# A decoder layer on eight cores: output weight taken column block by column block, and three late loads put in another order

### What does this kernel compute?

```python
merged = sigmoid(zf) * (fox @ w_br_fox) + sigmoid(zg) * (gla @ w_br_gla)
x = layer_norm(ALPHA * x + merged @ w_o, ln1_g, ln1_b)
# experts
q = (xt @ wq).reshape(T, PEER_HEADS, 2, PEER_HALF)
s = einsum('thpc,hpnc->thpn', q, subkeys)      # scores against the sub-keys
top_s, top_i = top_k(s, 16)                    # both halves, then 16 best of the 256 pairs
best_s, pos = top_k(top_s[..., 0, :, None] + top_s[..., 1, None, :], 16)
out = einsum('chk,chkd->cd', gelu(einsum('cd,chkd->chk', x, u_tab[idx])) * softmax(best_s), v_tab[idx])
x = layer_norm(ALPHA * x + out, ln2_g, ln2_b)
```

### What does the change do?

The pieces of `wo` come in the order block 0 upper, block 0 lower, block 1 upper, and so on; so each block is complete after two pieces, and its fold (the sum of its two partial products with the scaled own rows, and the statistics of the norm) is hung behind its own chunk. In the queue, the own rows and the norm's columns wait only for the last product with keys and values; the sub-keys, with the wait for the last product with the attention's values, are issued behind the last weight piece.

```diff
-BY_HALVES = ("bf", "wo")
+BY_HALVES = ("bf",)
...
-    "wo2": "wo_fold0 wo_fold1", "wo3": "wo_fold2 wo_fold3 x10", "wq1": "peer_scores0 x1_rows0",
+    "wo0": "wo_fold0", "wo1": "wo_fold1", "wo2": "wo_fold2", "wo3": "wo_fold3 x10", "wq1": "peer_scores0 x1_rows0",
...
                 if n == 2 * AT["wq", 1] + 1:
 
                     sp.wait_ge(S["piece_used"], KV_END)
-                    sp.wait_ge(S["pv_full"], PAIRS)
-                    sp.dma_start(sk[:, :, :], subkeys).then_inc(S["sk_loaded"], 16)
                     for dst, src in ((XN[:, :], x_own), (ln_cols[:, :, :], ln1_cols)):
                         sp.dma_start(dst, src).then_inc(S["late_loaded"], 16)
                 if n == PIECES - 1:
 
+                    sp.wait_ge(S["pv_full"], PAIRS)
+                    sp.dma_start(sk[:, :, :], subkeys).then_inc(S["sk_loaded"], 16)
                     sp.wait_ge(S["piece_used"], max(m for m in range(PIECES) if SLOT_KB[PLACE[m]] in (0, 4)) + 1)
```

### What does the profiler show before the change?

The page is one execution under the profiler, slowest core; times in us unless marked ns, Lnnn a source line. Parts: engine busy times, 40 slices in busy tenths (PEclk is TensorE's granted clock), DMA queues, the critical chain, the costliest instruction groups (busy, mean ns, idle before and its releaser), DMA issues.

```text
span 446.6 us, 5840 instructions; the slowest of 8 cores (440.0 to 446.6 us)
## 1 busy us (share of the span) xinstructions
PE 335.9 (75%) x2280; PEld 213.0 (48%) x2280; DVE 214.1 (48%) x490; ACT 115.6 (26%) x205; POOL 81.2 (18%) x99
## 2 busy tenths in 40 slices
PE   7999999999999999999887285264753444545443
PEld 3776788977887697697464241011211111111110
DVE  2625596231522432312535099999744444434462
ACT  3628741324723645302231032111000000000001
POOL 5000000000000000000007402172852343434100
PEclk9999999999999999999989566685965686686768
DMA  6999568882799999399978999999999999999992
GB/s 186 344 336 307 169 204 229 275 287 98 201 334 340 340 314 340 118 275 338 319 268 236 332 343 340 345 316 343 337 340 339 340 342 343 318 340 332 347 317 91
DMA packets 28991, 130.23 MB, mean 292 GB/s; under 512 B 3586, under 2 KB 3906, under 8 KB 21156
## 3 DMA queue, kind: packets, MB, share of 16 engines
q0 software_dynamic: 9792, 67.11, 44.6%
q1 hardware_dynamic: 17412, 59.89, 41.3%
q10 hardware_dynamic: 1760, 2.85, 2.8%
HBM read 129.55 MB, written 0.29 MB: 291 GB/s over the span
## 4 chain that ended last, share of the span: by engine, by line
PE 49%; DMA 28%; DVE 11%; issue 5%; another core or an unknown queue 3%; POOL 1%; ACT 1%; SPq 1%; POOLq 0%; DVEq 0%; ACTq 0%
DMA gathered<-in_uv_tab,expert 17%; PE bank L816 12%; PE bank L867 11%; PE bank L848 10%; DMA gathered<-in_uv_tab,row_of_u_and_v 6%; PE bank L1117 3%; PE bank L883 3%; PE bank L960 3%; DMA piece_raw<-in_w_pieces 3%; DMA ln_gain_bias_cols<-in_ln_cols 2%; DVE u_products L1443 2%; PE bank L833 1%; PE bank L985 1%; PE bank L892 1%
## 5 line engine op out<-in xcount | busy, mean ns | idle before, releaser
L1117 PE MATMUL bank<-gathered,select 128*64 128x512 f32 x256 | 84.4, 821 | 86.9 <-DVE select L1454 86.7
L548 POOL DMA_INDIRECT gathered<-in_uv_tab,expert x60 | 66.2, 1104 | 321.2 <-DVE expert L1384 225.4
L1443 DVE CUSTOM_DVE_ANT_0 u_products<-gathered,x_rows 128x1024 f32<-128x1024 f32 x64 | 77.0, 1225 | 59.6 <-DMA gathered<-in_uv_tab,expert 58.2
L1117 PEld LDWEIGHTS bank<-gathered,select 128*64 128x64 f32 x256 | 23.0, 188 | 149.0 <-DVE select L1454 100.9
L1130 DVE TENSOR_TENSOR piece_lo<-piece_raw,piece_hi 128x1024 fp32r<-128x1024 f32 x19 | 22.7, 1222 | 38.1 <-ACT piece_hi L569 38.1
L784 ACT ACTIVATE coefficients<-u_dots 128x4 f32<-128x4 f32 x16 | 3.3, 205 | 141.7 <-DVE u_dots L1443 141.7
L848 PE MATMUL bank<-piece_hi,xT_hi 128*128 128x256 f32 x128 | 36.6, 286 | 0.0
L848 PE MATMUL bank<-piece_lo,xT_hi 128*128 128x256 f32 x128 | 36.2, 283 | 0.0
L848 PE MATMUL bank<-piece_hi,xT_lo 128*128 128x256 f32 x128 | 36.2, 283 | 0.0
L867 PE MATMUL bank<-piece_raw,x_ownT 128*64 128x256 f32 x288 | 33.1, 381 | 0.0
L816 PE MATMUL bank<-xT_hi,piece_hi 128*128 128x512 f32 x80 | 31.8, 397 | 0.0
(11 more groups left out here) (252 smaller groups left out, 456.3 us busy)
## 6 DMA issues: line engine op xcount, KB each, us to landing
piece_raw<-in_w_pieces SPq DMA_DIRECT2D x103, 512.0 KB, 12.9
x_rows_raw<-in_x_rows SPq DMA_DIRECT2D x1, 2048.0 KB, 19.5
c_rows<-c_scratch ACTq DMA_DIRECT2D x16, 128.0 KB, 9.1
xT_raw<-in_xT SPq DMA_DIRECT2D x3, 512.0 KB, 10.4
subkeysT<-in_subkeys SPq DMA_DIRECT2D x1, 1024.0 KB, 10.1
gathered<-in_uv_tab,expert POOLq DMA_INDIRECT x60, 26.8
xT_raw<-in_xT SPq DMA_DIRECT2D x2, 256.0 KB, 7.1
piece_raw<-in_w_pieces ACTq DMA_DIRECT2D x2, 256.0 KB, 7.3
```

The costliest lines, as they stand in the source:

```text
L548: pool.indirect_dma_start(out=tiles[n % TILES][:, :], out_offset=None, in_=uv_tab, in_offset=bass.IndirectOffsetOnAxis(ap=place, axis=0)). ...
L1117: mm = pe.matmul(PS[0][half * OWN:(half + 1) * OWN, :], sel[b % 2][:, k - first, :], tiles[n % TILES][:, D + half * HALF:D + (half + 1) * ...
L1443: dve.tensor_tensor_reduce(out=u_junk[n % 2][:, :], in0=tiles[n % TILES][:, 0:D], in1=X1[:, :], scale=1.0, scalar=0.0, op0=ALU.mult, op1=A ...
```

### What were the times without the change?

| what | before |
|---|---|
| median of 3 runs | 448.49 us (447.87 to 467.69) |
| profiled execution, time and span of its slowest core | 448.35 us, 446.6 us |
| busy share: TensorE, VectorE, ScalarE, GpSimd | 75%, 48%, 26%, 18% |
| HBM traffic over the span | 291 GB/s, 129.55 MB read |
| bytes moved by the gathers' queue | 67.11 MB |
| DMA share and rate, 214 to 220 us | 1.01, 342 GB/s |
| DMA share and rate, 234 to 236 us | 0.00, 0 GB/s |
| products of `wo`, from first to last start | 211.4 to 218.1 us |
| first gather issued | 234.21 us |
| last gathered half landed | 439.37 us |

### Faster or slower?

Slower: a run takes 0.60% more time than it did.

| what | after |
|---|---|
| median | 451.65 us (before 448.69 us in the same comparison) |
| ratio to before | 1.0060, 95% interval 1.0043 to 1.0078 |
| profiled execution, time and span of its slowest core | 451.65 us, 449.9 us (core 7) |
| busy share of TensorE | 77% |
| products of `wo`, first to last start | 212.7 to 219.4 us |

The change made the kernel slower by 0.6%, about 2.7 us. That lies within the 2% that was forecast as likeliest, but a change of 0.2 us had been the forecast. Against the forecast range, 446.0 to 451.5 us, the result is at the very edge: the median of 451.65 us lies 0.15 us above it, while the measured ratio on the 448.49 us from which the forecast started gives 451.2 us, just inside. The reason lies in a stretch of 10 us.

What follows compares the result with a forecast made beforehand. From the first gather on, the gathers' traffic was taken to bound the kernel, so the first gather's start counts. 448.49 + 0.4 (first gather later) - 0.2 (queue fed better) gave 448.7 us, range 446.0 to 451.5.

Steps and rivals of the forecast that it cites:

- The first gather sets the end: From the first gather on, the gathers' traffic bounds the kernel: 67 MB at about 340 GB/s, 234.2 to 439.4 us.
- The small loads (own rows of x, the norm's columns) land early enough: In SyncE's queue: issued some 3 us earlier, landing about 4 us earlier, near 212.5 instead of 216.34 us.
- keep pace with the products, which wins 1.3 us: Last fold begins soon after 218.4 us, products with the query weight near 222.5 instead of 223.88 us, 1.3 us earlier.
- The sub-keys land near 231.5 us and TensorE waits 1.6 us: Ahead of the scores: last behind 13.9 MB of loads; the wait eats the 1.3 us, first gather moves by +0.4 us.
- forecast moment of need: Ahead of the first gather: the scores against the sub-keys would be wanted near 229.9 us.
- The scores (the products with the sub-keys) are wanted near 229.9 us: After the products with the query weight, begun near 222.5 us; the scores had begun at 231.16 us before.
- a queue fed a little better: A term of the forecast sum for the load queue: 0.2 us taken off the kernel's time.
- The prediction's strongest way to slower: Sub-keys behind the whole backlog land at 234 to 236 us, scores and gathers start 4 us later: 452.5 us; no chance given.

### Why the prediction held within 2% and failed in its sum

The prediction forecast 448.7 us, a change of +0.2 us, with a range up to 451.5 us; measured were 451.65 us, or +0.6% (interval 0.43% to 0.78%), some 2.7 us: 0.15 us beyond the range as a time, and just inside it as a ratio (451.2 us). The main cause of the loss is the place of the sub-keys, the 1 MB that the first scores of the experts need, in the queue. As the queue's last large transfer they landed at 228.7 to 234.7 us, and on all eight cores the first scores began within 0.1 us of that landing. With the whole change and only the sub-keys put ahead of the last twelve weight pieces the kernel took 446.37 us, 0.9967 of before (0.9948 to 0.9986); with them put ahead of the last four pieces it took 445.91 us, 0.9940 of before; and with the loads moved but the output weight still used by halves it lost as much as with the whole change, 451.36 us or 1.0075. The kernel before took 448.13 us beside these.

Point by point:

- **The first gather sets the end: right.** It moved from 234.2 to 238.3 us on the slowest core, and the first to the last gather took 179.4 us before and 178.9 us after.
- **The small loads (own rows of x, the norm's columns) land early enough and the folds (each sums the products of one block of the output weight) keep pace with the products, which wins 1.3 us: right in size.** The columns landed at 214.2 us on core 7, not near 212.5 as forecast, but still ahead of the first fold at 214.7. From the first product with the output weight to the first with the query weight it was 12.3 us before on seven of eight cores and 11.0 to 11.1 us after on all. The reason given was only half right. The prediction took the norm's columns for what held the folds, from core 7, where they landed 5.0 us after the first product. On core 0 they landed 3.7 us after it, and the first fold still began only 4.6 us after it, when the first block's second piece had been used; on all cores but core 7 that first fold began 4.6 to 4.7 us after the first product, while the columns had landed anywhere from 1.6 to 4.6 us after it. With the block order alone and the loads as before, the kernel took 446.84 us, 0.9974 of before (0.9948 to 1.0000); a gain of about 1.2 us, though at the edge of what can be told from none.
- **The sub-keys land near 231.5 us and TensorE waits 1.6 us: the step that failed.** On the slowest core they landed at 234.7 us, 3.2 us later than forecast, and the chain shows a wait of 5.37 us. Of the 3.2 us, 1.3 were there before anything that the change touches: core 7 began its products with the output weight at 212.7 instead of 211.4 us, and SyncE the run of twelve pieces ahead of the moved loads at 180.28 instead of 179.00 us. About one more is a misreading. The landing was taken for the moment at which the DMA rate fell off, near 231.6 us before; but the last weight piece of the kernel before, issued at 216.3 us, landed 16.3 us later, at 232.6 us. The lines are those of the last two pieces, and the shorter landing is that of the last:

```profile
L491 SPq DMA_DIRECT2D piece_raw<-in_w_pieces x2: 1059/2178/3296, 213.0 to 216.3; - x2
...
DMA to landing us min/median/max: 16.3/17.4/18.4
```

  The rest, 0.8 us, is a longer tail: after the change the rate fell from 430 GB/s at 230 us to 188 at 232, 57 at 233 and 8 GB/s at 234 us, and only then was the transfer whole. That the order of the loads hardly moves the end of the queue held: the last weight piece had landed at 229.4 to 233.4 us from core to core, and on cores 1 to 5 the sub-keys, now last, landed within 0.2 us of that; on core 0 they landed 1.7 us earlier, and on cores 6 and 7 1.7 and 2.1 us later, where the products with the output weight also began 2.1 and 1.3 us later. So the landing of the last piece, read in the kernel before, was the better forecast: on core 7 it gives 232.6 us, 2.7 us behind the forecast moment of need, and already a loss.
- **The scores (the products with the sub-keys) are wanted near 229.9 us: nearly right, by luck.** TensorE was ready at 229.4 us, because a start 1.3 us late and a second gain of 1.6 us nearly cancelled. The prediction took the 7.3 us from the first product with the query weight to the scores as fixed. In the kernel before they took 5.7 us on three cores and 7.2 to 7.4 us on five, among them the slowest. The granted clock shows why. Core 7 before, then after (window; length; busy us and count of each engine; clock; DMA share; GB/s):

```profile
224.00:226.00 2.00, 2.00 (x11) 1.19 (x12) 0.83 (x4) 0.63 (x3) 0.00 (x0) 0.64 1.09 348
226.00:228.00 2.00, 2.00 (x12) 1.18 (x10) 0.00 (x0) 0.38 (x1) 0.00 (x0) 0.51 0.94 311
```

```profile
224.00:226.00 2.00, 2.00 (x19) 1.79 (x19) 0.72 (x3) 0.51 (x2) 0.00 (x0) 1.00 1.02 342
226.00:228.00 2.00, 2.00 (x24) 1.35 (x20) 0.00 (x0) 0.38 (x1) 0.00 (x0) 1.00 0.98 338
```

Before, TensorE had waited 1.5 us for the norm on this core (1.3 us on the others), and on five cores the granted clock then fell to its lower level, 1.2 GHz, under the query products: the chain of core 7 has 23 of them in 4.62 us, and 22 in 2.95 us after the change. After it the folds end sooner, that wait is gone, and from 218 to 228 us the clock stays at 2.4 GHz on all eight cores. This is a second gain, of 1.6 us, which the prediction did not have; it too was swallowed by the wait for the sub-keys. The Trainium skill, "TensorE: Matmul & The Clock Gate", in its part on the HAM clock gate, says that this gate is throttled by default and that activity is what releases it. By that, a closed gap can pay beyond its own length, and the rows agree: a gap of 1.3 to 1.5 us was followed by the lower level on five cores, at a cost of 1.6 us more. The profiled executions of all six kernels bear it out: of 18 waits of 1.1 us or more for this norm 11 were followed by the lower clock under the query products, and of 30 cores on which it was 0.9 us or less, or none, not one was.

On core 7 the parts give the whole: 1.3 us late from the start, less 1.4 for the folds, less 1.6 for the clock, plus 5.3 for the sub-keys is +3.6 us at the scores (231.2 to 234.8). The clock, fallen to 0.50 in the wait, added 0.5 us from the scores to the first gather (3.0 us before, 3.5 after; on cores 0 and 4, where it was still 1.00, it stayed at 3.0), and the gathers themselves took 0.5 us less. The 0.2 us that the forecast took off for a queue fed a little better are not shown by any run.

The prediction's strongest way to slower, that the sub-keys land at 234 to 236 us on the slowest core and the kernel takes 452.5 us, is in the main what happened. It was told as the tail of the range, though nothing in the profile made it unlikely: the sub-keys were moved behind all the traffic, with a need near 229.9 us and a landing near 231.5 us by its own sum.

What makes the tail is not settled by a run here. The Trainium skill, "DMA: Bandwidth & Descriptors", in its section on why a DMA increments its semaphore by 16 and not by 1, says that one transfer runs on up to 16 DMA engines that finish independently, and that only the full count means that all its data has landed. By that the landing follows the slowest engine and not the mean rate; the trace agrees so far that the mean DMA share of the 16 engines fell through 0.78, 0.45 and 0.14 before the landing, but no view here tells one engine from another.

### What carries over to other kernels?

When loads change places in one full queue, write down for each the moment at which it is wanted and the moment at which it lands, the second from issue and landing and not from the rate at which the queue drains. What goes last must be what is wanted last; here the weight pieces behind the sub-keys were wanted only after the scores, and four of them put behind were enough. Read such moments on every core: what holds the slowest core in one execution may hold few others.

### What did the runs show of the hardware?

- A gap of 1.3 to 1.5 us in TensorE's work ahead of the query products was followed by the lower clock on five of eight cores, and not on the other three (all three with 1.3 us), in the same program and execution. That cost about 1.6 us on each of the five. Over the profiled executions of all six kernels it was 11 of 18 such gaps (1.1 to 2.4 us), and none of the 30 others, where it was 0.9 us or less or there was none.
- The time from issue to landing of the 1 MB load differed with what was queued ahead of it: 6.4 to 10.1 us behind a queue that had just paused for 10 us (the kernel before), 18.1 to 19.6 us as the last large load behind the whole backlog, and 16.8 to 21.4 us with four pieces behind it. Being last is not what makes it long.
- At the end of the backlog the core's DMA rate fell from 430 to 8 GB/s over 4 us, with only two loads of 4 KB issued behind the last large one.
- With that last large load exchanged, a weight piece before and the sub-keys after, the queue's last large landing stayed within 0.2 us on five of eight cores.
